# Experts' first products: both halves of a unit summed out of PSUM by one VectorE operation

## The chip, the cores and the metric

The kernel runs on one core of one Trainium2 chip. TensorE (PE) multiplies matrices and writes the results to PSUM; VectorE (DVE) and ScalarE (ACT) work element by element, out of PSUM or out of SBUF; GpSimd (POOL) does a few small roots; SyncE (SP) starts the transfers. Each engine works through its own list of instructions in order and waits on semaphores for the others. The metric is the time of one launch in microseconds (us), the median of several.

## What is computed

The reference is two transformer blocks one after the other, for 256 tokens of width 1024: feed-forward layers, several kinds of attention, and at the end a layer of 16384 small experts (PEER). The change touches the expert layer only:

```
q = h @ w_q                       # 8 heads, 2 x 128 columns each
s = q . subkeys                   # 128 scores for each half key
s1, i1 = top_k(s[:, :, 0], 16); s2, i2 = top_k(s[:, :, 1], 16)
top_s, e = top_k of all s1 + s2, 16 pairs    # chosen experts, i1 * 128 + i2
g = softmax(top_s)
a = gelu(h . w_down[e])
y = sum over the chosen experts of g * a * w_up[e]
```

## The kernel before

**Arithmetic.** All operands are f32. A matmul in full precision is made of three: each operand is split into a high part in the format that TensorE takes (`fp32r`) and a low part, the rest, and hi x hi + hi x lo + lo x hi is summed in PSUM.

**Weights.** All weights come from memory as a stream of units of 1 MB (128 partitions x 2048 numbers). SyncE loads a unit into one of three buffers (`raw`, line 262). ScalarE copies it to its high part (`split_hi`, line 276), VectorE subtracts that to get the low part (`split_lo`, line 281), and TensorE uses both. The buffer of `raw` is free again after `split_lo`.

**The expert layer.** The kernel doesn't gather experts. It multiplies the tokens with all 16384 columns of `w_down`, 512 at a time (a chunk; 32 chunks of two units each), applies gelu, and parks the result in memory; meanwhile the routing (scores, best keys, best pairs, softmax) is worked out, and a table with a weight for each token and expert is scattered by small f16 matmuls. After that the parked chunks are read again, weighed with the table, and multiplied with `w_up`.

**Slots.** The layer is written as a loop over slots, the same loop on each engine (`tensor_peer`, `scalar_peer`, `vector_peer`, `sync_peer`). Slots 0 to 7 make the queries, slots 8 to 71 the experts' first products (one unit each), from slot 72 on the second products. In slot s, TensorE multiplies unit s, and ScalarE and VectorE finish unit s - 1 and split the weights of unit s + 2.

**A unit of the first products** (`tensor_experts`, line 2382) fills a pair of PSUM banks, (4, 5) for the first unit of a chunk and (6, 7) for the second. The stationary operand is a block of weights, the moving one the tokens. With the high weights TensorE moves 512 columns, the high tokens (256) and the low tokens (256) side by side, so that a bank holds two halves of 256 columns that must be added; with the low weights it moves the high tokens only, into the first half. For the sum, ScalarE copies the second halves of both banks to a staging buffer (`scalar_low`, line 2422), and VectorE adds the first halves to it (`vector_sum`, line 2428). Then ScalarE applies gelu in place (line 2433) and SyncE parks the chunk. Three staging buffers (`mid` and two parts of `one_i`) are used in turn. TensorE waits for the sum of the same half of the chunk before (line 2392) before it writes a pair of banks anew:

```
if c:
    pe.wait_ge(*dve_done["summed", c - 1, half])
```

**The order on VectorE** in a slot of this stage: the sum, then the routing work of that slot (in slots 9 to 28 the search for the best keys and pairs: `max`, `max_index`, `match_replace`; in slots 29 to 36 ranks, weights and a gather; in slots 38 to 61 the one-hot tables for the scatter), then `split_lo` of the unit two slots ahead. On ScalarE: the copy of the second halves, `split_hi`, gelu, and now and then a piece of the routing.

Of the kernel before, what the change touches and what calls it, by code (L numbers as in the profile page):

```python
# [11 lines left out]
ACT = mybir.ActivationFunctionType  # L12
ALU = mybir.AluOpType
AX = mybir.AxisListType.X
# [131 lines left out]
def build(nc, a, stop=None):  # L146
    with ExitStack() as ctx:
# [3 lines left out]
        def sem(name):  # L151
            return ctx.enter_context(nc.semaphore(name))


        pe_done, act_done = Signal(sem("pe_done")), Signal(sem("act_done"))
# [13 lines left out]
        chunk_parked, table_parked = [sem(f"chunk_parked{i}") for i in range(3)], [sem(f"table_parked{i}") for i in range(3)]  # L169
# [18 lines left out]
        banks = ctx.enter_context(nc.psum_tensor("banks", [P, 8, BLK], F32))  # L188
# [82 lines left out]
        def split_hi(act, u):  # L271
            if u < N_UNITS and u not in plain:
                act.wait_ge(unit_loaded[u % RING], 16 * (u // RING + 1))
                if u >= RING:
                    act.wait_ge(*pe_done["used", u - RING])
                act.activation(w_hi[:, u % RING, :, :], raw[:, u % RING, :, :], ACT.Copy).then_inc(*act_done.mark("w_hi", u))  # L276
# [173 lines left out]
        def scalar_normed(act, key, part, name, prev, banks=(6, 7, 2, 3), meanwhile=None):  # L450
            for i in (0, 1):
                scalar_lift(act, key, 4 * part + 2 * i, KC, banks[2 * part + i], lambda k: gain(name, k), x_hi)
            if part:
                wait_h(act, prev, 1)
                scalar_squares(act, key, h_tile, D, 0)
                if meanwhile:
                    meanwhile()
                act.wait_ge(*pool_done["rstd", key])
# [1623 lines left out]
        N_BLK, PER = 4, 4  # L2082
# [3 lines left out]
        Q_UNITS, UPS = 2 * N_BLK, 2 * (N_BLK + N_CHUNKS)  # L2086
        N_SLOTS = UPS + 2 * N_CHUNKS
        PIECE = 16
        N_PIECES, N_TABLES, N_STAGES, N_READS = NKEYS // PIECE, 3, 3, 4
# [33 lines left out]
        PAIRS_P = ((4, 5), (6, 7))  # L2123
# [9 lines left out]
        def octs_of(slot):  # L2133
            return [o for o in range(N_OCT) if oct_slot(o) == slot]
# [29 lines left out]
        def scalar_queries(act, n):  # L2164
            for i in (0, 2):
                turned_out(act, 0, ("peer", n), i, whole(qt[:, PER * n:PER * n + PER, :], i, 2), i // 2, 1.0)

        def scalar_scores(act, n):
            for t in range(NT):
                act.wait_ge(*pe_done["scores", n, t])  # L2170
                l0 = t * 16 + PER * n
                act.activation(scores[:, l0:l0 + PER, :], bank[2 + t][:, :].rearrange("p (a b) -> p a b", a=PER),
                               ACT.Copy).then_inc(*act_done.mark("scores", n, t))
# [105 lines left out]
        def scalar_by_rank(act, side):  # L2279
            act.wait_ge(*dve_done["routed", "where"])  # L2280
            act.activation(by_rank[side], keys_of[:, :, side, :].unsqueeze(3).broadcast_to([P, n_pairs, TOPK, TOPK]),
                           ACT.Copy).then_inc(*act_done.mark("routed", "ranked", side))
# [45 lines left out]
        def scalar_table(act, o):  # L2328
            if o >= N_STAGES:
                act.wait_ge(table_parked[o % N_STAGES], 16 * (o // N_STAGES))  # L2330
            act.wait_ge(*pe_done["scattered", o])
            for i in range(2):
                act.activation(oct_table[:, o % N_STAGES, :, 4 * i:4 * i + 4, :].rearrange("p q t j -> p t q j"),
                               bank[((0, 1), (2, 3))[o % 2][i]][:, :].rearrange("p (t q j) -> p t q j", t=4, q=N_PIECES),
                               ACT.Copy, scale=1.0 / ROUTE_SCALE).then_inc(*act_done.mark("table", o))
# [24 lines left out]
        def scalar_scaled(act):  # L2360
            for t in range(NT):
                act.activation(scaled_h[:, t, :], h_tile(t), ACT.Copy, scale=rstd(t)).then_inc(*act_done.mark("scaled_h"))
# [10 lines left out]
        def scalar_scaled_lift(act, half):  # L2373
            for i in range(2):
                scalar_lift(act, ("scaled", half), 2 * i, EC, 2 + i, lambda k: gain("ffn", EC * half + k), wide_hi[half])
# [33 lines left out]
        def evacuate(act, n):  # L2409
            for t in range(NT):  # L2410
                act.wait_ge(*pe_done["block", "wide", n, t])
                act.activation(qn[:, t, n * BLK:(n + 1) * BLK], bank[PAIRS_P[n % 2][t]][:, :], ACT.Copy,
                               scale=rstd(t)).then_inc(*act_done.mark("evacuated", n, t))

        def wide_stage(c, half):
            return stages[c % N_STAGES][:, half, :].rearrange("p (f t) -> p f t", f=2)

        def wide_part(half, part):
            b = PAIRS_P[half][0]
            return banks[:, b:b + 2, part * T:(part + 1) * T]  # L2420

        def scalar_low(act, c, half):
            act.wait_ge(*pe_done["block", "wide", N_BLK + c, half])
            if c >= N_STAGES and half == 0:
                act.wait_ge(chunk_parked[c % N_STAGES], 16 * (c // N_STAGES))
            act.activation(wide_stage(c, half), wide_part(half, 1), ACT.Copy).then_inc(*act_done.mark("low_out", c, half))

        def vector_sum(dve, c, half):
            dve.wait_ge(*act_done["low_out", c, half])
            dve.tensor_tensor(wide_stage(c, half), wide_part(half, 0), wide_stage(c, half),  # L2430
                              ALU.add).then_inc(*dve_done.mark("summed", c, half))

        def scalar_gelu(act, c, half):
            act.wait_ge(*dve_done["summed", c, half])
            stage = stages[c % N_STAGES][:, half, :]
            act.activation(stage, stage, ACT.Gelu_apprx_tanh).then_inc(*act_done.mark("evacuated", N_BLK + c, half))
# [104 lines left out]

        def scalar_peer(act, prev):
            for s in range(N_SLOTS):
                if Q_UNITS < s <= UPS:
                    scalar_low(act, (s - 1) // 2 - N_BLK, (s - 1) % 2)
                split_hi(act, q0 + s + LEAD)
                if s == 0:
                    scalar_normed(act, "ffn", 1, "ffn", prev)
                if s % 2 == 0 and 2 <= s <= Q_UNITS:
                    evacuate(act, s // 2 - 1)  # L2550
                if Q_UNITS < s <= UPS:
                    scalar_gelu(act, (s - 1) // 2 - N_BLK, (s - 1) % 2)
                if s in (3, 5, 7, 9):
                    scalar_queries(act, s // 2 - 1)
                if s == 1:
                    scalar_scaled(act)
                if s in (4, 6, 8, 10):
                    scalar_scores(act, s // 2 - 2)
                if s in (5, 7):
                    scalar_scaled_lift(act, (7 - s) // 2)  # L2560
                if s in (28, 29):
                    scalar_by_rank(act, s - 28)
                if s == 30:
                    act.wait_ge(*dve_done["routed", "less"])
                    act.activation(buf["expv"], buf["expv"], ACT.Exp).then_inc(*act_done.mark("routed", "exp"))
                if s == 32:
                    act.wait_ge(*pe_done["routed", "expv"])
                    act.activation(routed[:, 2, :], bank[0][:, 0:T], ACT.Copy, scale=ROUTE_SCALE).then_inc(*act_done.mark("routed", "weight"))
                if s == 37:
                    act.wait_ge(*pe_done["routed", "col_i"])  # L2570
                    act.activation(routed[:, 0:2, :].rearrange("p a b -> p (a b)"), bank[1][:, :],
                                   ACT.Copy).then_inc(*act_done.mark("routed", "at"))
                for o in octs_of(s - 2):
                    scalar_table(act, o)
                if s >= UPS - 2 and s % 2 == 0 and s < UPS - 2 + 2 * N_CHUNKS:
                    scalar_second(act, (s - UPS + 2) // 2)

        def vector_peer(dve):
            for s in range(N_SLOTS):
# [3 lines left out]
                if Q_UNITS < s <= UPS:  # L2583
                    vector_sum(dve, (s - 1) // 2 - N_BLK, (s - 1) % 2)
# [213 lines left out]
        block = ctx.enter_context(nc.Block())  # L2798
# [98 lines left out]
```

## Time and profile before

| | |
|---|---|
| median of 3 runs | 2047.73 us (2047.65 to 2048.09) |
| the profiled execution | 2047.67 us |
| its span, first to last instruction | 2045.9 us |
| TensorE busy | 2031.1 us (99%) |
| VectorE busy | 1541.4 us (75%) |
| ScalarE busy | 1082.5 us (53%) |
| granted TensorE clock | full speed in all of the 40 slices |

The span is the time from the first to the last instruction; the launch takes some 1.8 us more. Busy times are sums over the span, and the share of an engine in one stage can be quite another than its mean. An engine's idle time is listed with the event that ended it (the releaser).

### The profile page before, as it was taken

What the parts mean: (1) busy time and instruction counts of PE and PEld (TensorE: products, weight loads), DVE (VectorE), ACT (ScalarE), POOL (GpSimd) and SP (SyncE); (2) the same over time, 40 slices, a digit from 0 to 9 for tenths busy, and PEclk for the clock granted to TensorE, in tenths of its full rate; (3) what the DMA queues carried; (4) which work ended last, traced back from release to release, by engine and by line L of the source; (5) the groups of instructions that cost most, each with busy time, mean ns of one, the idle gap of its engine ahead of it and who ended that gap; (6) DMA issues with size and microseconds to landing.
All of it is one profiled execution on the core that took longest, in us unless ns stands there. A gap on an engine that the chain in (4) does not pass through costs nothing.

```text
span 2045.9 us, 26281 instructions
## 1 busy us (share of the span) xinstructions
PE 2031.1 (99%) x10343; PEld 1712.2 (84%) x10343; DVE 1541.4 (75%) x2458; ACT 1082.5 (53%) x1344; POOL 31.2 (2%) x42
## 2 busy tenths in 40 slices
PE   9999999999999999999999999999999999999998
PEld 7888888888888888888888888888888888888887
DVE  7876768876977566887675755899988857767675
ACT  6445664446444556444557556556566654444443
POOL 0100000001000000000100000000000000000000
PEclk9999999999999999999999999999999999999999
DMA  7654345554555443555554435476799998777773
GB/s 262 226 201 172 123 153 201 194 197 166 206 191 201 154 155 109 201 189 194 184 204 147 183 124 206 155 237 226 229 287 287 298 330 325 299 307 280 279 287 113
DMA packets 97033, 433.76 MB, mean 212 GB/s; under 512 B 7728, under 2 KB 41152, under 8 KB 52496
## 3 DMA queue, kind: packets, MB, share of 16 engines
q1 hardware_dynamic: 95584, 426.51, 58.6%
q0 software_dynamic: 1328, 5.58, 0.8%
q8 instruction: 83, 1.36, 0.3%
q14 instruction: 38, 0.31, 0.0%
HBM read 397.46 MB, written 34.60 MB: 211 GB/s over the span
## 4 chain that ended last, share of the span: by engine, by line
PE 94%; DVE 3%; ACT 1%; issue 1%; DMA 0%; SPq 0%; POOL 0%; POOLq 0%; DVEq 0%; ACTq 0%
PE banks L314 23%; PE banks L316 23%; PE banks L315 23%; PE banks L2403 12%; PE banks L2402 5%; PE banks L319 3%; PE banks L2324 1%; PE banks L987 1%; DVE w_lo L281 1%; PE banks L955 1%; PE banks L2405 1%; DVE arena L640 0%; DMA h<-in_x 0%; ACT w_hi L276 0%; PE banks L2160 0%
## 5 line engine op out<-in xcount | busy, mean ns | idle before, releaser
L281 DVE TENSOR_TENSOR w_lo<-raw,w_hi 128x2048 fp32r<-128x2048 f32 x335 | 766.2, 2290 | 277.0 <-ACT w_hi L276 275.3
L276 ACT ACTIVATE w_hi<-raw 128x2048 fp32r<-128x2048 f32 x335 | 640.4, 1914 | 484.0 <-PE banks L316 465.1
L314 PE MATMUL banks<-w_hi,x_both 128*128 128x512 f32 (+2 forms) x1568 | 612.3, 391 | 1.5 <-DVE arena L888 0.6
L316 PE MATMUL banks<-w_hi,x_both 128*128 128x512 f32 (+2 forms) x1568 | 608.2, 388 | 0.0
L315 PE MATMUL banks<-w_lo,x_both 128*128 128x512 f32 (+2 forms) x1568 | 607.8, 388 | 0.0
L314 PEld LDWEIGHTS banks<-w_hi,x_both 128*128 128x128 f32 x1568 | 294.4, 188 | 61.2 <-ACT mid L1010 0.8
L316 PEld LDWEIGHTS banks<-w_hi,x_both 128*128 128x128 f32 x1568 | 294.3, 188 | 59.6
L315 PEld LDWEIGHTS banks<-w_lo,x_both 128*128 128x128 f32 x1568 | 294.5, 188 | 57.9
L314 PE MATMUL banks<-w_hi,a_both 128*128 128x512 f32 x608 | 239.5, 394 | 0.2 <-DVE a_both L1075 0.2
L316 PE MATMUL banks<-w_hi,a_both 128*128 128x512 f32 x608 | 236.8, 390 | 0.0
L315 PE MATMUL banks<-w_lo,a_both 128*128 128x512 f32 x608 | 236.7, 389 | 0.0
L640 DVE STREAM_TRANSPOSE arena<-mid 32x128 f32<-32x128 f32 x640 | 193.6, 302 | 9.1
L2403 PE MATMUL banks<-x_both,w_hi 128*128 128x512 f32 x512 | 193.6, 401 | 0.0
L2403 PE MATMUL banks<-a_both,w_hi 128*128 128x512 f32 x512 | 184.8, 396 | 0.0
L2402 PE MATMUL banks<-a_both,w_lo 128*128 128x256 f32 x512 | 142.6, 279 | 0.0
L316 PEld LDWEIGHTS banks<-w_hi,a_both 128*128 128x128 f32 x608 | 114.1, 188 | 23.8
L314 PEld LDWEIGHTS banks<-w_hi,a_both 128*128 128x128 f32 x608 | 114.2, 188 | 23.1 <-DVE a_both L1075 0.4
L315 PEld LDWEIGHTS banks<-w_lo,a_both 128*128 128x128 f32 x608 | 114.3, 188 | 22.7
L2403 PEld LDWEIGHTS banks<-a_both,w_hi 128*128 128x128 f32 x512 | 96.1, 188 | 23.0
L2402 PE MATMUL banks<-x_both,w_lo 128*128 128x256 f32 x384 | 107.3, 279 | 0.0
L2403 PEld LDWEIGHTS banks<-x_both,w_hi 128*128 128x128 f32 x512 | 96.2, 188 | 11.6
L2402 PEld LDWEIGHTS banks<-a_both,w_lo 128*128 128x128 f32 x512 | 96.5, 188 | 0.0
(231 smaller groups left out, 1743.4 us busy)
## 6 DMA issues: line engine op xcount, KB each, us to landing
raw<-in_w SPq DMA_DIRECT2D x337, 1024.0 KB, 4.8
parked_t<-arena SPq DMA_DIRECT2D x32, 512.0 KB, 9.8
arena<-parked_t SPq DMA_DIRECT2D x8, 2048.0 KB, 10.0
arena<-parked_a SPq DMA_DIRECT2D x32, 512.0 KB, 5.8
parked_a<-one_i SPq DMA_DIRECT2D x21, 512.0 KB, 8.4
parked_a<-mid SPq DMA_DIRECT2D x11, 512.0 KB, 8.1
raw<-in_w SPq DMA_DIRECT2D x12, 256.0 KB, 7.8
one_i<-in_alibi POOLq DMA_DIRECT2D x1, 1024.0 KB, 6.0
```

What stands on the lines that cost most here:

```text
L276: act.activation(w_hi[:, u % RING, :, :], raw[:, u % RING, :, :], ACT.Copy).then_inc(*act_done.mark("w_hi", u))
L281: e.tensor_tensor(w_lo[:, u % RING, :, :], raw[:, u % RING, :, :], f32(w_hi[:, u % RING, :, :]), ALU.subtract).then_inc(*dve_done.mark("w_ ...
L314: pe.matmul(out, hi, w_hi[:, s, b, 0:width], start=start, stop=False)
L315: pe.matmul(out, hi, w_lo[:, s, b, 0:width], start=False, stop=False)
L316: return pe.matmul(out, lo, w_hi[:, s, b, 0:width], start=False, stop=stop)
L319: return pe.transpose(out, src, ident[0:src.shape[0], 0:src.shape[0]])
L640: last = dve.transpose(dst[:, :, :, q, :], src[:, :, :, o, :])
L955: last = pe.matmul(bank[b][:, j * nk:(j + 1) * nk], self.q(h0 + j, n), self.k(h0 + j)[:, k0:k0 + nk], start=True, stop=not self.masks)
L987: last = pe.matmul(bank[b][:, (j if self.wide else 0) * P:(j + 1 if self.wide else 1) * P], self.v(rh + j, tile), ext[:, r % 2, (j * len(t ...
L2324: last = pe.matmul(bank[banks[j // 4]][:, j % 4 * P:(j % 4 + 1) * P], hot_i[:, slot, j // 2, :, j % 2], hot_j[:, slot, 1 + k, j // 2, :, j ...
L2402: pe.matmul(out[:, 0:T], w_lo[:, s, k // 2, at:at + P], hi, start=False, stop=False)
L2403: last = pe.matmul(out[:, :], w_hi[:, s, k // 2, at:at + P], both, start=k == 0, stop=k == KC - 1)
```

## The change

VectorE's sum is no longer an addition of two operands. It is a reduction over the innermost axis of a view of both banks in which the two halves of a bank stand next to each other (`s`, two numbers 256 apart). ScalarE's copy is left out. VectorE now waits for TensorE's unit itself, and for the staging buffer to be parked, which ScalarE waited for ahead of its copy.

```diff
-        def scalar_low(act, c, half):
-            act.wait_ge(*pe_done["block", "wide", N_BLK + c, half])
+        def vector_sum(dve, c, half):
+            dve.wait_ge(*pe_done["block", "wide", N_BLK + c, half])
             if c >= N_STAGES and half == 0:
-                act.wait_ge(chunk_parked[c % N_STAGES], 16 * (c // N_STAGES))
-            act.activation(wide_stage(c, half), wide_part(half, 1), ACT.Copy).then_inc(*act_done.mark("low_out", c, half))
-
-        def vector_sum(dve, c, half):
-            dve.wait_ge(*act_done["low_out", c, half])
-            dve.tensor_tensor(wide_stage(c, half), wide_part(half, 0), wide_stage(c, half),
+                dve.wait_ge(chunk_parked[c % N_STAGES], 16 * (c // N_STAGES))
+            b = PAIRS_P[half][0]
+            dve.tensor_reduce(wide_stage(c, half), banks[:, b:b + 2, :].rearrange("p f (s t) -> p f t s", s=2), AX,
                               ALU.add).then_inc(*dve_done.mark("summed", c, half))
...
         def scalar_peer(act, prev):
             for s in range(N_SLOTS):
-                if Q_UNITS < s <= UPS:
-                    scalar_low(act, (s - 1) // 2 - N_BLK, (s - 1) % 2)
                 split_hi(act, q0 + s + LEAD)
```

In ScalarE's list, at the first units of the experts' first products, this stood before (`w_hi` is the high part of a unit of weights, L2436 is gelu, `arena` holds scores and turned queries):

```order
497 L869 ACTIVATE arena<-banks 128x512 x2
498 L2426 ACTIVATE mid<-banks 128x512
499 L276 ACTIVATE w_hi<-raw 128x2048
500 L2436 ACTIVATE mid<-mid 128x512
501 L2172 ACTIVATE arena<-banks 128x512 x2
502 L2426 ACTIVATE one_i<-banks 128x512
503 L276 ACTIVATE w_hi<-raw 128x2048
504 L2436 ACTIVATE one_i<-one_i 128x512
```

And this stands there now (gelu has become L2433):

```order
496 L869 ACTIVATE arena<-banks 128x512 x2
497 L276 ACTIVATE w_hi<-raw 128x2048
498 L2433 ACTIVATE mid<-mid 128x512
499 L2172 ACTIVATE arena<-banks 128x512 x2
500 L276 ACTIVATE w_hi<-raw 128x2048
501 L2433 ACTIVATE one_i<-one_i 128x512
```

The split of the weights is now the first thing in a slot. On VectorE no instruction changes its place; each sum, L2430 before, is the reduction L2427 now.

## Rows read from the trace of the kernel before

**Rows 1.** The page: busy time of each engine, and the chain by engine.

```profile
PE 2031.1 (99%) x10343; PEld 1712.2 (84%) x10343; DVE 1541.4 (75%) x2458; ACT 1082.5 (53%) x1344; POOL 31.2 (2%) x42
PE 94%; DVE 3%; ACT 1%; issue 1%; DMA 0%; SPq 0%; POOL 0%; POOLq 0%; DVEq 0%; ACTq 0%
```

**Rows 2.** Busy time by stretch: searches, two rounds of scatter, last units.

```profile
core 0: us, PE busy (x) PEld busy (x) DVE busy (x) ACT busy (x) POOL busy (x), PEclk, DMA share, GB/s
1318.98:1459.84 140.86, 140.86 (x809) 122.72 (x808) 136.83 (x393) 84.23 (x82) 0.00 (x0) 1.00 0.69 232
1502.59:1523.25 20.66, 20.66 (x164) 18.19 (x162) 18.20 (x22) 12.86 (x18) 0.00 (x0) 1.00 0.92 281
1634.18:1680.93 46.75, 46.75 (x283) 40.80 (x281) 23.88 (x16) 25.53 (x29) 0.00 (x0) 1.00 0.99 338
```

**Rows 3.** Timeline of VectorE, one slot and the next sums (start, length).

```profile
1318.98 0.69 DVE L2430 TENSOR_TENSOR one_i<-banks,one_i 128x512 f32<-128x512 f32 x1 [2.21 <-ACT one_i L2426]
1319.59 0.86 DVE L2183 MAX8 arena<-arena 128x8 f32<-128x128 f32 x4
...
1322.72 2.28 DVE L281 TENSOR_TENSOR w_lo<-raw,w_hi 128x2048 fp32r<-128x2048 f32 x1
1324.92 0.69 DVE L2430 TENSOR_TENSOR one_i<-banks,one_i 128x512 f32<-128x512 f32 x1
...
1330.17 0.69 DVE L2430 TENSOR_TENSOR one_i<-banks,one_i 128x512 f32<-128x512 f32 x1 [0.42 <-ACT one_i L2426]
```

**Rows 4.** The chain and the timeline of TensorE: first products of units.

```profile
1332.08 0.47 PE banks L2403 x2
1337.68 0.47 PE banks L2403 x2
...
1464.06 0.38 PE L319 MATMUL banks<-consts_sb,arena 128*128 128x128 f32 x2
1464.20 0.48 PE L2403 MATMUL banks<-x_both,w_hi 128*128 128x512 f32 x1
```

**Rows 5.** Timeline of ScalarE in the same slot.

```profile
1318.35 0.60 ACT L2426 ACTIVATE one_i<-banks 128x512 f32<-128x512 f32 x1 [3.46 <-PE banks L2403]
1318.84 1.91 ACT L276 ACTIVATE w_hi<-raw 128x2048 fp32r<-128x2048 f32 x1
1320.64 0.62 ACT L2436 ACTIVATE one_i<-one_i 128x512 f32<-128x512 f32 x1
```

**Rows 6.** ScalarE's copy, line 2426: what it waits for.

```profile
its engine sat idle before it (us, times) until:
  PE banks L2403: 142.1, 60
```

**Rows 7.** Waits of VectorE from 1319.7 to 1459.9 us (total, times, longest).

```profile
DVE mid L2430 <- ACT mid L2426: 1.2, 3, 0.4
DVE one_i L2430 <- ACT one_i L2426: 1.1, 2, 0.7
```

**Rows 8.** VectorE's groups by shape: count, busy us, mean ns, idle before.

```profile
L2430 DVE TENSOR_TENSOR one_i<-banks,one_i 128x512 f32<-128x512 f32 x42 | 28.9, 688 | 31.4 <-ACT one_i L2426 31.1
L1042 DVE TENSOR_REDUCE stat<-banks 128x2 f32<-128x512 f32 x20 | 13.8, 691 | 5.4 <-PE banks L960 4.8
L1042 DVE TENSOR_REDUCE stat<-banks 128x2 f32<-128x256 f32 x20 | 8.4, 422 | 2.3 <-PE banks L960 1.8
L2245 DVE TENSOR_REDUCE arena<-arena 128x16 f32<-128x256 f32 x1 | 0.4, 408 | 0.0
L2456 DVE TENSOR_TENSOR gated<-arena 128x512 f32<-128x512 f32 x64 | 65.0, 1058 | 0.0
L2309 DVE TENSOR_TENSOR arena<-iota_rep,arena 128x1024 f16<-128x1024 f16 x32 | 21.8, 681 | 0.0
```

**Rows 9.** Timeline of VectorE at the end of the stretch of searches and ranks.

```profile
1459.84 0.68 DVE L2430 TENSOR_TENSOR one_i<-banks,one_i 128x512 f32<-128x512 f32 x1
1460.44 0.42 DVE L2276 SCALAR_TENSOR_TENSOR arena<-banks,arena 128x256 f16<-128x256 f32 x1
1461.10 2.29 DVE L281 TENSOR_TENSOR w_lo<-raw,w_hi 128x2048 fp32r<-128x2048 f32 x1 [0.25 <-ACT w_hi L276]
1464.89 0.69 DVE L2430 TENSOR_TENSOR one_i<-banks,one_i 128x512 f32<-128x512 f32 x1 [1.50 <-ACT one_i L2426]
1466.69 2.29 DVE L281 TENSOR_TENSOR w_lo<-raw,w_hi 128x2048 fp32r<-128x2048 f32 x1 [1.10 <-ACT w_hi L276]
1470.72 0.69 DVE L2430 TENSOR_TENSOR one_i<-banks,one_i 128x512 f32<-128x512 f32 x1 [1.73 <-ACT one_i L2426]
```

**Rows 10.** The sums alone, from 1318.9 to 1459.8 us: busy us and count.

```profile
1318.90:1459.80 140.90, 17.17 (x25) 1.00 0.69 232
```

## The prediction

> **What bounds the kernel now.** I read the page first: TensorE is busy for 99% of the span, and 94% of the chain that ended last is TensorE's [rows 1]. A microsecond taken from another engine is therefore worth nothing unless TensorE waits for it, and a microsecond added elsewhere costs nothing until TensorE has to wait. So the question is how much room the other engines have in the stage that is changed, and for that I took the stretch view of it next. From 1318.98 to 1459.84 us TensorE has no gap at all: 140.86 of 140.86 us. VectorE is busy for 136.83 us of it, ScalarE for 84.23 [rows 2]. VectorE is almost as full as TensorE, ScalarE is not. The cause is what VectorE does between two sums: it searches the scores for the best keys (maxima, their places, replacements), then splits one unit of weights (2.28 us). That is about 5.3 to 5.9 us of VectorE [rows 3] against 5.60 us of TensorE for one unit [rows 4]. The change moves work towards the engine that has no room.
>
> **What the change removes.** Each of the 64 units loses one ScalarE copy of 0.60 us, which stands ahead of the sum and of the weight split in ScalarE's queue [rows 5]. ScalarE waits for TensorE ahead of 60 of these copies, 142.1 us in total [rows 6], so the copy is covered by ScalarE's own idle time and its removal alone moves the end by 0. What VectorE gets from it: a sum for which VectorE stands ready starts when the copy would have started. At the start of the stretch that is 1318.35 in place of 1318.98 [rows 3, 5], 0.63 us earlier. Within the stretch VectorE's waits for that copy are 1.2 + 1.1 = 2.3 us [rows 7]; I count them all as saved.
>
> **What it adds.** The sum becomes a reduction that reads 1024 numbers per partition out of PSUM and writes 512, where the addition wrote 512 from two operands in 0.69 us [rows 8]. The trace has no such form, so its price R has to be bounded. Nearest are the reductions for softmax's maxima, also out of PSUM: 422 ns for 256 numbers read and 691 ns for 512 [rows 8]. That is 269 ns for 256 more, so 1024 should take 691 + 2 x 269 = 1229 ns, **R = 1.23 us**. A reduction into 16 results takes 408 ns for 256 numbers [rows 8], so I find no charge for a result. The upper bound is an operation that reads its second operand with a step: the weighing of the activations, 1058 ns for 512 numbers where the addition takes 688 [rows 8], 0.72 ns more for every number read with a step. The new operation reads the two halves of one sum 256 numbers apart, in turn. If every one of its 1024 reads paid that, R would be 1.23 + 0.74 = 1.97 us. Below, R is bounded by the old sum, 0.69 us, if two numbers were read at a time. I take 1.23: it is the only price of this operation, out of this memory. The stepped row is SBUF's, not PSUM's, and another kind of operation. The Trainium skill (Advanced Engine Details and Errata, Memory Cachelines) speaks against my choice: it says that PSUM too is read in short lines and wants two neighbouring numbers together, while it names a large loss only for matmuls. By it the sum would move towards the upper bound; no row of this trace reads PSUM with a step on VectorE.
>
> **What lies on the path.** In VectorE's queue every sum stands behind the split before it, and the next searches and splits stand behind the sum. TensorE waits for a sum before it writes the same pair of banks again, one unit later, and for the split of the weights, which stands just ahead of a sum. So VectorE may fall behind TensorE by one unit less the sum, 5.6 - 1.2 = 4.4 us; what it is late beyond that, TensorE waits.
>
> The bill for the whole stretch, with the time of the sum that starts at 1459.84 in the old trace [rows 9]: 25 sums lie in the stretch before it [rows 10]. Its new start is 1459.84 - 0.63 - 2.3 + 25 x (R - 0.69). It ends R later, and only then can TensorE begin the unit that began at 1464.20 [rows 4]. The delay is 1459.84 - 2.93 + 25 x (R - 0.69) + R - 1464.20 = **26 R - 24.5 us**. With R = 1.23 that is 32.0 - 24.5 = 7.5 us. It appears in several short TensorE waits, from some ten units into the stretch on, and not in one: earlier units have fewer added sums behind them, and every wait paid there is not paid again.
>
> What is late next: after this sum VectorE has waits of 0.25 + 1.50 + 1.10 + 1.73 = 4.6 us within two units [rows 9]. Two dearer sums take 1.1 of them, so about 3.5 of the 4.4 us of lateness are made good, and the rest is within the room. Then the routing table is scattered. There three units take 20.66 us of TensorE and 18.20 us of VectorE [rows 2]; three dearer sums make 18.20 + 1.62 = 19.8, which still fits. The last units have VectorE at 23.88 of 46.75 us [rows 2]. So nothing more is added there, and nothing can be won back, since TensorE is full until the end. Of the moved waits, the wait for a free staging buffer now stands ahead of VectorE's sum and not ahead of ScalarE's copy; the buffer is three chunks old, so I cost it at nothing, and if that cover were gone the searches and the split behind it would be late by the same time. ScalarE's gelu comes later with the sum, and the next split's high part is queued behind it; ScalarE's 56 idle us of 141 [rows 2] cover that. Restarting TensorE after a wait may cost some tenths in all; they are within the range.
>
> **The sum.** The profiled execution took 2047.67 us (span 2045.9), and the median of the runs shown is 2047.73, so no correction is needed. 2047.67 + 7.5 = **2055.2 us**, 0.37% slower. About 0.2%, 4.1 us, is what a measurement of this kernel can tell from no change; by the formula that is R = 1.10 us, and TensorE does not wait at all below R = 0.94 us.
>
> **Rivals.** *No change*: the reduction takes two numbers at a time. VectorE can do that in some operations: the comparisons on f16 give 1024 results in 0.68 us [rows 8]. Then R is near 0.69, 26 R - 24.5 is below zero, VectorE hides the sum, and the time is 2047.7. It decides at R = 0.94 and leaves the noise at 1.10. Against it stand the reductions on f32, which pay 1.05 ns per number read. *The stepped read is dear*: R = 1.97 gives 26 x 1.97 - 24.5 = 26.7 us by the end of the stretch. In the scatter stretch three sums then add 3 x 1.28 = 3.84, 22.0 against 20.66 us, 1.4 us for each three units; with 24 such units another 11 us. Together 38, so 2085 us. For it speaks the stepped row [rows 8], against it that this row is not PSUM's; a half-dear read (R = 1.6) would give 17 us and 2 to 3 more, near 2067. *Faster*: only if ScalarE's copy held TensorE somewhere; the stretch without a gap [rows 2] leaves no place for that. At most some tenths, 2047.5.
>
> **How the numbers follow.** Reduction at the price of its kin, 2055.2 us (its own range 2053 to 2057, since each 0.05 us in R is 1.3 us and not all 2.3 us of waits may be saved): 0.60. No change, or less than 4 us of it: 0.14. Dear read: 0.24, and of that a third at 2066 or less. Faster: 0.02. The range from 2047.5 to 2066 takes in the first two and that third, 0.82. Faster 0.02, same 0.14, slower 0.60 + 0.24 = 0.84.
>
> **What would show it.** In the new profile: the reduction's mean duration (1.23, or 0.7, or towards 2.0); waits of TensorE for VectorE at the experts' first products between 1370 and 1470 us, with a sum near 7.5; VectorE without a wait of its own in that stretch; no TensorE wait in the scatter stretch and the same time from there to the end as before. I am wrong in the price if the duration differs, and wrong in the bill if the duration is 1.23 and TensorE's waits are far from 7.5 us.

## The result, and the profile after

The changed kernel takes 2054.34 us (median of 7 runs, 2053.70 to 2055.19), against 2047.88 us of the kernel before (7 runs, 2047.64 to 2048.87). The ratio is 1.0032 (95% interval 1.0022 to 1.0041): 6.5 us slower. The profiled execution took 2055.19 us with a span of 2053.4.

The page has the two rows of [rows 1] again, and VectorE's share of the chain has grown from 3% to 8%:

```profile
PE 2033.3 (99%) x10343; PEld 1713.1 (83%) x10343; DVE 1573.9 (77%) x2458; ACT 1054.4 (51%) x1280; POOL 31.2 (2%) x42
PE 89%; DVE 8%; ACT 1%; issue 1%; DMA 0%; SPq 0%; POOL 0%; POOLq 0%; DVEq 0%; ACTq 0%
```

Line 2427 is the new sum; durations are minimum, median and maximum in ns:

```profile
L2427 DVE TENSOR_REDUCE one_i<-banks x42: 1214/1220/1226, 1319.5 to 1699.0; 128x512 f32<-128x1024 f32 x42
L2427 DVE TENSOR_REDUCE mid<-banks x22: 1216/1220/1225, 1305.9 to 1687.8; 128x512 f32<-128x1024 f32 x22
```

It takes 1.22 us, every time. That is the price that the reductions for softmax had pointed to [rows 8].

The stretch view, for the same 25 sums as [rows 2] and for one round of the scatter (columns: length, then busy time of PE, PEld, DVE, ACT and POOL, granted clock, DMA share, GB/s):

```profile
1319.51:1470.33 150.82, 147.22 (x831) 127.44 (x830) 149.48 (x393) 74.45 (x57) 0.00 (x0) 0.99 0.67 219
1530.85:1551.54 20.69, 20.69 (x164) 18.20 (x162) 19.73 (x24) 11.73 (x15) 0.00 (x0) 1.00 0.99 311
```

In the first row the roles are exchanged. VectorE has 149.48 of 150.82 us, and the rest are gaps between the short search operations; TensorE, which had no gap, now has 3.6 us of them. In the scatter VectorE has 19.73 of 20.69 us and TensorE no gap.

TensorE's waits in the whole stage (total, times, longest), and its weight loads' waits ("issue": the profile shows no releaser). All four waits of TensorE are for the new sum, and the weight loads wait at the same four units:

```profile
PE banks L2403 <- DVE mid L2427: 3.1, 2, 1.8
PE banks L2403 <- DVE one_i L2427: 0.5, 2, 0.3
...
PEld banks L2403 <- issue: 4.8, 4, 2.1
```

The first and the last of the four, which is also the longest:

```profile
1387.87 0.47 PE L2403 MATMUL banks<-x_both,w_hi 128*128 128x512 f32 x1 [1.23 <-DVE mid L2427]
...
1424.47 0.47 PE L2403 MATMUL banks<-x_both,w_hi 128*128 128x512 f32 x1 [1.83 <-DVE mid L2427]
```

The end of the stretch on VectorE answers to [rows 9], and the unit behind it on TensorE to [rows 4]:

```profile
1470.33 1.22 DVE L2427 TENSOR_REDUCE one_i<-banks 128x512 f32<-128x1024 f32 x1
1471.46 0.41 DVE L2276 SCALAR_TENSOR_TENSOR arena<-banks,arena 128x256 f16<-128x256 f32 x1
1471.79 2.28 DVE L281 TENSOR_TENSOR w_lo<-raw,w_hi 128x2048 fp32r<-128x2048 f32 x1
1473.99 1.22 DVE L2427 TENSOR_REDUCE one_i<-banks 128x512 f32<-128x1024 f32 x1
1475.13 2.28 DVE L281 TENSOR_TENSOR w_lo<-raw,w_hi 128x2048 fp32r<-128x2048 f32 x1
1477.60 1.23 DVE L2427 TENSOR_REDUCE one_i<-banks 128x512 f32<-128x1024 f32 x1 [0.19 <-PE banks L2403]
...
1471.69 0.47 PE L2403 MATMUL banks<-x_both,w_hi 128*128 128x512 f32 x1
```

The unit that began at 1464.20 begins at 1471.69, 7.49 us later. Not all of this is the change: this execution was already late when the stage began. Its first product stood at 1298.68 before and stands at 1299.84 now. These 1.16 us go back to the first loads of the kernel, in the first 13 us of the span, and differ from execution to execution: in the nine profiled here the product stands between 1298.33 and 1299.84. Before and now:

```profile
1298.68 0.48 PE L2403 MATMUL banks<-x_both,w_hi 128*128 128x512 f32 x1
...
1299.84 0.48 PE L2403 MATMUL banks<-x_both,w_hi 128*128 128x512 f32 x1
```

So the stage itself adds 7.49 - 1.16 = **6.33 us**, close to the 6.5 us of the medians. At the sum of 1477.60 VectorE waits for TensorE again: it has caught up, as its last row of [rows 9] would have it, and from there to the end TensorE is as far behind as at 1471.69.

### The profile page after: what moved, and what is told of

It is laid out like the page before. It is cut to its first block, busy times and chain, and to the rows that moved or that the text cites. A ratio compares the mean times of both kernels' runs of the same rounds, so it can differ in the third digit from the quotient of the medians.

```text
span 2053.4 us, 26217 instructions
## 1 busy us (share of the span) xinstructions
PE 2033.3 (99%) x10343; PEld 1713.1 (83%) x10343; DVE 1573.9 (77%) x2458; ACT 1054.4 (51%) x1280; POOL 31.2 (2%) x42
## 4 chain that ended last, share of the span: by engine, by line
PE 89%; DVE 8%; ACT 1%; issue 1%; DMA 0%; SPq 0%; POOL 0%; POOLq 0%; DVEq 0%; ACTq 0%
PE banks L314 23%; PE banks L315 23%; PE banks L316 23%; PE banks L2403 8%; PE banks L2402 4%; DVE w_lo L281 3%; PE banks L319 3%; PE banks L2324 1%; PE banks L987 1%; PE banks L955 1%; DVE arena L2186 1%; DVE one_i L2427 1%; DVE arena L2183 1%; PE banks L2405 1%; DVE arena L2190 0%
```

## The experiments

Two theories stood against each other, and two more beside them. **A**: VectorE's list is full in the stretch with the searches, the dearer sum overfills it, and TensorE pays what is over. **B**: the time comes from the moved waits and the new order on ScalarE and VectorE. **C**: each reduction costs TensorE a little wherever it stands. **D**: the delay is TensorE's slower clock after a wait. Ratios are to the kernel before on the same chip.

**The changed waits with a cheap operation.** The reduction is replaced by one that carries the first halves alone:

```diff
-            dve.tensor_reduce(wide_stage(c, half), banks[:, b:b + 2, :].rearrange("p f (s t) -> p f t s", s=2), AX,
-                              ALU.add).then_inc(*dve_done.mark("summed", c, half))
+            dve.tensor_scalar(wide_stage(c, half), banks[:, b:b + 2, 0:T], 1.0, None,
+                              ALU.mult).then_inc(*dve_done.mark("summed", c, half))
```

> VectorE only carries the first halves of a unit out of PSUM (the second halves are left out of the sum), 512 numbers read instead of 1024; ScalarE's copy is gone and the waits are those of the changed kernel. Theory A (the end is set by the dearer VectorE operation alone): an operation of about 0.69 us, no TensorE wait at the first products, 2047.9 us as before. Rival B (the moved waits and the new order on ScalarE and VectorE cost the time): 2053 to 2054.5 us as in the changed kernel.

Measured: 2048.08 us against 2048.04; ratio 1.0000 (0.9991 to 1.0009). The operation and the old stretch of [rows 2] in this kernel:

```profile
L2427 DVE TENSOR_SCALAR one_i<-banks x42: 674/691/694, 1319.0 to 1692.1; 128x512 f32<-128x512 f32 x42
...
1318.98:1459.84 140.86, 140.86 (x809) 122.73 (x808) 137.30 (x393) 71.97 (x57) 0.00 (x0) 1.00 0.70 235
```

With an operation of the old length the change costs nothing and gains nothing: TensorE has no gap, and ScalarE's 12 us less are idle time. B falls. It also shows the answer to the question whether the removal alone brings anything: it doesn't.

**The reduction in one part of the stage alone.** Early is the stretch with searches and ranks, late the scatter and the last units. The diff is that of the early kernel; the late one has `c >= 15` in it:

```diff
+        def reduced(c):
+            return c < 15
         def scalar_low(act, c, half):
+            if reduced(c):
+                return
...
         def vector_sum(dve, c, half):
+            if reduced(c):
+                dve.wait_ge(*pe_done["block", "wide", N_BLK + c, half])
...
+                dve.tensor_reduce(wide_stage(c, half), banks[:, b:b + 2, :].rearrange("p f (s t) -> p f t s", s=2), AX,
+                                  ALU.add).then_inc(*dve_done.mark("summed", c, half))
+                return
```

> The reduction without ScalarE's copy for the first 15 chunks (slots 9 to 38, the stretch with the searches), copy and addition for the other 17. Theory A (only the stretch in which VectorE is full pays): all of the delay, 2054.3 us, with the TensorE waits at the same units. Rival C (each reduction costs TensorE a little, wherever it stands, for instance by reading PSUM for longer): 30 of 64, so about 3 us, 2050.9 us.

> Copy and addition for the first 15 chunks, the reduction without a copy for the last 17 (scatter and the units behind it). Theory A: VectorE has room there, no TensorE wait, 2047.9 us. Rival C: 34 of 64, about 3.4 us, 2051.3 us.

Measured: early 2054.12 us, ratio 1.0030 (1.0019 to 1.0042); late 2047.79 us, ratio 0.9998 (0.9989 to 1.0008). Within the intervals all of the delay is in the first part and none in the second; C falls. Late, TensorE has no gap from 1480 to 1640 us, though VectorE has 151.15 us of work there, where the kernel before had 139.28:

```profile
1480.00:1640.00 160.00, 160.00 (x1244) 140.69 (x1243) 151.15 (x167) 89.79 (x109) 0.00 (x0) 1.00 0.95 293
```

Twelve added microseconds of VectorE are free there, thirteen in the stretch before cost six.

**The reduction for every second unit** (`return half == 1` in the same edit, with `half` as an argument).

> The reduction without a copy for every second unit (the second unit of each chunk), copy and addition for the other. Theory A: the bill of the stretch is 12 dearer sums, 12 x 0.53 = 6.4 us, less some 3.3 us of saved waits and the 4.4 us of room, so TensorE waits for nothing or for some tenths: 2047.9 to 2048.4 us. Rival C (cost per reduction): half of 6.4 us, 2051.1 us.

Measured: 2049.46 us, ratio 1.0008 (0.9999 to 1.0017), 1.4 us slower. The interval just takes in no change, but all 11 launches (2049.10 to 2049.92) lie above all 29 of the kernel before (2047.38 to 2048.71). Half of the sums cost a fifth of the time and not a half: there is a threshold, as A has it. But the delay is 1.4 us and not some tenths. The trace shows two reasons. The first: my bill looked at the sum of 1459.84 only; most of the delay here is there six units earlier. In the kernel before:

```profile
1427.59 0.69 DVE L2430 TENSOR_TENSOR one_i<-banks,one_i 128x512 f32<-128x512 f32 x1
...
1430.01 0.39 PE L2403 MATMUL banks<-x_both,w_hi 128*128 128x512 f32 x1
```

and with every second sum dearer:

```profile
1429.67 1.22 DVE L2439 TENSOR_REDUCE one_i<-banks 128x512 f32<-128x1024 f32 x1
...
1431.04 0.47 PE L2403 MATMUL banks<-x_both,w_hi 128*128 128x512 f32 x1 [0.57 <-DVE one_i L2439]
```

The sum that TensorE needs at 1430.01 ended at 1428.28 before, 1.7 us ahead. That one at 1459.84 ended at 1460.52, 3.7 us ahead of 1464.20. With half the load the narrower place counts; with the full load the later one does, since the cost piles up until there.

The second: half of the units keep ScalarE's copy here, and my bill counted their saved waits as well. VectorE still waits for one such copy ahead of this place, though it is late:

```profile
1423.58 0.69 DVE L2443 TENSOR_TENSOR one_i<-banks,one_i 128x512 f32<-128x512 f32 x1 [0.67 <-ACT one_i L2431]
```

The 0.67 us are more than the 0.57 us for which TensorE waits at 1431.04. So part of the 1.4 us belongs to the copies that this kernel keeps and not to its dearer sums; how much, no run separates.

**The dearer sum without the removal.** The kernel before, with the reduction in place of the addition; ScalarE's copy stays and VectorE waits for it:

```diff
-            dve.tensor_tensor(wide_stage(c, half), wide_part(half, 0), wide_stage(c, half),
+            b = PAIRS_P[half][0]
+            dve.tensor_reduce(wide_stage(c, half), banks[:, b:b + 2, :].rearrange("p f (s t) -> p f t s", s=2), AX,
                               ALU.add).then_inc(*dve_done.mark("summed", c, half))
```

> The reduction, with ScalarE's copy of the second halves kept in front of it (its result is overwritten): the dearer sum alone, without what the change removes. Theory A: the copy is covered by ScalarE's idle time and VectorE, once it is late, doesn't wait for it; only the first sum of the full stretch starts 0.6 us later, so 2054.3 + 0.6 = 2054.9 us. Rival B (the removal of the copy and the moved waits cost the time): 2047.9 us.

Measured: 2055.87 us, ratio 1.0040 (1.0026 to 1.0053), 7.8 us slower. The dearer sum alone makes the delay, and the removal of the copy takes back some 1.4 us of it, more than the 0.6 expected. The rest is one place at which VectorE still waits for the copy, though it is late (ScalarE above, VectorE below):

```profile
1423.58 0.63 ACT L2437 ACTIVATE mid<-mid 128x512 f32<-128x512 f32 x1 [4.81 <-DVE mid L2431]
1424.12 3.60 ACT L2281 ACTIVATE arena<-arena 128x4096 bf16<-128x4096 f32 x1
1427.63 0.58 ACT L2426 ACTIVATE one_i<-banks 128x512 f32<-128x512 f32 x1
...
1428.24 1.23 DVE L2431 TENSOR_REDUCE one_i<-banks 128x512 f32<-128x1024 f32 x1 [0.67 <-ACT one_i L2426]
```

The copy is queued behind 3.60 us of routing work on ScalarE (L2281), and that started late because the gelu ahead of it (L2437) waited for VectorE's late sum. 0.6 + 0.67 = 1.27 us is the difference, to about a tenth.

**More work on VectorE.** The changed kernel with a small operation on 128 numbers behind each of the first 30 sums, into a buffer that is free there:

```diff
+            if c < 15:
+                if c or half:
+                    dve.wait_ge(*dve_done["more"])
+                dve.tensor_tensor(gated[:, 0, 0:128], gated[:, 1, 0:128], gated[:, 2, 0:128],
+                                  ALU.add).then_inc(*dve_done.mark("more"))
```

> The changed kernel with one more small VectorE operation (128 numbers, about 0.21 us from start to start) behind each sum of the first 15 chunks. Theory A (VectorE's list is the bound of the stretch): 25 of them lie ahead of the sum that sets the end, 25 x 0.21 = 5.2 us more, 2059.5 us. Rival D (the delay is TensorE's slower clock after a long wait, not VectorE's bill): no fixed relation to the added work; with the same one slow spell the time stays near 2054.3, with a second one 2056.

Measured: 2059.50 us, ratio 1.0056 (1.0042 to 1.0070), 5.2 us above the changed kernel's 2054.34, and 4.9 us if each of the two is taken against the kernel before that was measured beside it. A expects 5.2. The rows show the step: the next operation starts 0.20 us after the small one, so 25 of them make 5.0 us.

```profile
1475.06 1.22 DVE L2427 TENSOR_REDUCE one_i<-banks 128x512 f32<-128x1024 f32 x1
1476.19 0.28 DVE L2432 TENSOR_TENSOR gated<-gated 128x128 f32<-128x128 f32 x1
1476.39 0.42 DVE L2276 SCALAR_TENSOR_TENSOR arena<-banks,arena 128x256 f16<-128x256 f32 x1
```

Once VectorE is the bound of the stretch, each of its microseconds is one of the kernel's. That speaks against D as well.

**The step in PSUM.** The reduction reads neighbours instead of numbers 256 apart, and so sums the wrong pairs:

```diff
-            dve.tensor_reduce(wide_stage(c, half), banks[:, b:b + 2, :].rearrange("p f (s t) -> p f t s", s=2), AX,
+            dve.tensor_reduce(wide_stage(c, half), banks[:, b:b + 2, :].rearrange("p f (t s) -> p f t s", s=2), AX,
```

> The reduction reads two neighbouring numbers for each result instead of two that lie 256 apart (so wrong pairs are summed); count, length and waits as in the changed kernel. If a step in PSUM costs nothing on VectorE, 1.22 us as with the step, and 2054.3 us. If a part of the 1.22 us is the step, it is shorter, each 0.05 us of it worth 1.3 us in the time.

Measured: 2053.89 us, ratio 1.0030 (1.0019 to 1.0041), and the operation takes the same time:

```profile
L2427 DVE TENSOR_REDUCE one_i<-banks x42: 1216/1220/1226, 1318.0 to 1697.5; 128x512 f32<-128x1024 f32 x42
```

A step of 256 numbers in PSUM costs this reduction nothing that shows. The page of the Trainium skill that I set against my choice (Advanced Engine Details and Errata, Memory Cachelines) names a large loss for matmuls alone, and the runs don't carry it over to this operation: 1.22 us either way.

**The clock.** In the profiled execution of the changed kernel TensorE ran at the lower of its two levels (granted clock 0.50) for 3.4 us, beginning 1.1 us after its longest wait (1.83 us); in that of the early kernel it waited as long at the same unit and stayed at the upper level. The rows are the stretch behind the wait, in the changed kernel and in the early one:

```profile
1425.60:1429.00 3.40, 3.40 (x12) 2.91 (x11) 3.40 (x7) 3.40 (x2) 0.00 (x0) 0.50 0.50 212
...
1424.50:1428.00 3.50, 3.50 (x21) 3.05 (x20) 3.50 (x7) 3.50 (x2) 0.00 (x0) 1.00 0.51 215
```

TensorE lost about 1.6 us there: against the old trace the unit that begins at 1424.47 is 5.64 us late, and the next one, at 1431.67, 7.25. Yet the early kernel's stage adds 6.28 us and that of the kernel with neighbours, at the upper level through the whole stage too, 6.34, both worked out as above from the first product at 1298.68 and the unit at 1464.20, against 6.33 with the slow spell. The two starts in the early kernel, and then in the kernel with neighbours:

```profile
1298.83 0.48 PE L2403 MATMUL banks<-x_both,w_hi 128*128 128x512 f32 x1
...
1470.62 0.47 PE L2403 MATMUL banks<-x_both,w_hi 128*128 128x512 f32 x1
...
1298.33 0.48 PE L2403 MATMUL banks<-x_both,w_hi 128*128 128x512 f32 x1
...
1470.19 0.47 PE L2403 MATMUL banks<-x_both,w_hi 128*128 128x512 f32 x1
```

The early kernel pays the 1.6 us in two further waits, restarts included, that the changed kernel's execution doesn't have, one for VectorE and one for ScalarE's split of the weights:

```profile
PE banks L319 <- DVE arena L2249: 0.7, 1, 0.7
...
PE banks L2403 <- ACT w_hi L276: 0.4, 1, 0.4
```

While TensorE was slow, VectorE caught up by as much. D falls as the cause of the 6.3 us: VectorE's list sets when the stretch ends, and TensorE's slow spell lies within the time that it would have waited. Elsewhere the clock may count for a little: of the seven launches of the kernel with neighbours, the four with a mean granted clock of 1.000 took 2053.66 to 2053.89 us and the three with 0.998 took 2054.11 to 2054.33; where these lost the time isn't shown.

## Why the prediction was right

**What bounds the kernel.** Right: TensorE alone counted, VectorE was the engine without room, ScalarE's copy was covered. The first kernel without the copy and with a cheap operation stands at 2048.08 us. One reading was off: of the 5.25 us from 1324.92 to 1330.17, the lower of the two lengths that I gave for VectorE's work in a slot, 0.42 us are a wait [rows 3], so the work is 4.8 us. The bill doesn't use it.

**The price.** 1.23 us was taken, 1.22 was measured. The rows that carried it were the same kind of operation, a reduction (there for maxima), out of the same memory. The upper bound from the stepped row in SBUF did not apply, and the rival of two numbers at a time neither. That row is a multiplication; that its step is what makes it dear was my reading, and no run tests it.

**The bill.** 26 R - 24.5 with the measured 1.22 gives 7.2 us; the stage adds 6.33. The mis-sized term is the waits that the change saves VectorE: I counted 2.3 us from [rows 7]. Measured: the 25 slots took 140.86 us before [rows 2] and should take 140.86 + 25 x 0.53 = 154.1; they take 150.82, so 3.3 us were saved, 1.0 us more. A wait is counted from the end of the operation before, but on VectorE the next one can start earlier: 0.08 us earlier behind a sum, 0.69 us long with the next start 0.61 after it [rows 3]. So each listed wait is a little longer than it says, and three starts that are late by 0.10 to 0.14 us are not listed at all. Followed from sum to sum through both traces, the five listed waits saved 2.7 us and these three 0.6. The first sum of the stretch starts at 1319.51 - 1.16 = 1318.35, just where I put it. With 3.3 for 2.3, 1.22 for 1.23 and the 0.14 us from the sum's end (1471.55) to TensorE's start (1471.69), the bill gives 1459.84 - 0.63 - 3.3 + 25 x 0.53 + 1.22 + 0.14 - 1464.20 = 6.3 us. The 3.3 is taken from the same stretch, so this sum shows where the time lies and is no second test.

**Where it shows.** Listed waits at four units from 1387.87 to 1424.47 us, none in the scatter, VectorE without a wait of its own in the stretch, the same time from there on: as said. TensorE's listed waits sum to 3.6 us and not to 7.5, and by the sign that I had set the bill would be wrong. The sign was badly chosen: the idle time of the matmuls is counted from their modelled ends, and restarts and the slow spell are not in it. The delay of a unit's first matmul against the old trace is the measure that closes: 4.5 us up to the fourth wait, 1.6 in the slow spell, 0.2 from there to 1471.69, together 6.33.

**ScalarE's cover.** I let ScalarE's idle time cover the later gelu and the split behind it. At one unit it doesn't: in the early kernel and in the one with neighbours TensorE waits 0.4 us for `w_hi`. The end of the stretch is not moved by it, since VectorE's list sets that end (6.28, 6.34 and 6.33 us with and without this wait).

**One place is not enough.** The bill at a single sum was right for the full load, but not for half of it (experiment with every second unit, 1.4 us for some tenths expected, a part of it from the kept copies). The margin has to be read at each place where TensorE waits.

The experiments point to no kernel that beats both: the best (the reduction in the late part only) is the same as before, since TensorE has no gap left to close.

## What to carry to other kernels

Before two operations on two engines are merged into one, look at the busy time of the engine that receives it in that stage, not over the whole span: here it was 75% over the span and 97% in the stretch that decided. Added work on an engine beside the bound is free up to a threshold, the least margin between its result and the start that needs it, and from there on it costs its full length. For a view with a step, look for a row from the same memory before charging one from another.

## What the runs showed of the hardware

A VectorE reduction of f32 out of PSUM takes 1.22 us for 1024 numbers per partition, whether two neighbours or two numbers 256 apart are summed. With the reductions of 256 and 512 numbers [rows 8], the step from 422 over 691 to 1220 ns is about 1.04 ns for each number read; those two write 2 results and this one 512, and no price of the results shows. In SBUF a multiplication with one stepped operand takes 1058 ns for 512 [rows 8]; that the step is the reason is not tested. And a TensorE wait of 1.83 us was followed, 1.1 us after the restart, by 3.4 us at half the clock in one execution and by none in another.
